# Moving the gate multiply of chunked attention from the attention stage to GpSimd in the branch merge

**Profiler page.** The page is one execution under the profiler, slowest core; times in us unless marked ns, Lnnn a source line. Parts: engine busy times, 40 slices in busy tenths (PEclk is TensorE's granted clock), DMA queues, the critical chain, the costliest instruction groups (busy, mean ns, idle before and its releaser), DMA issues. The chain is left out here.

```text
span 3477.4 us, 62113 instructions
## 1 busy us (share of the span) xinstructions
PE 3078.4 (89%) x23542; PEld 2556.9 (74%) x23542; DVE 1812.6 (52%) x3217; ACT 1286.5 (37%) x2648; POOL 650.1 (19%) x563
## 2 busy tenths in 40 slices
PE   6998798894999998969927999999999969979799
PEld 5776797684999995648725888878888846658687
DVE  5555343072555554655454578566676546643333
ACT  4222333152444445851042332342323347740132
POOL 0000000061233330023243223243232211100000
PEclk8999899996999998989968999999999979989899
DMA  3211775253233333126444322353223261144543
GB/s 116 73 60 60 232 232 176 75 158 109 91 131 130 131 121 101 69 90 208 148 146 133 106 76 67 115 172 122 88 76 94 91 195 49 30 179 154 199 142 118
DMA packets 300047, 423.12 MB, mean 122 GB/s; under 512 B 42032, under 2 KB 193456, under 8 KB 294448
## 3 DMA queue, kind: packets, MB, share of 16 engines
q1 hardware_dynamic: 249232, 379.68, 33.2%
q10 hardware_dynamic: 50592, 40.38, 3.7%
HBM read 270.56 MB, written 149.42 MB: 121 GB/s over the span
## 5 line engine op out<-in xcount | busy, mean ns | idle before, releaser
L106 PE MATMUL pj_pp<-h_hi,pj_whi 128*128 128x512 f32 x1344 | 525.7, 391 | 32.4 <-DVE pj_wlo L2775 26.0
L107 PE MATMUL pj_pp<-h_lo,pj_whi 128*128 128x512 f32 x1344 | 524.4, 390 | 0.0
L108 PE MATMUL pj_pp<-h_hi,pj_wlo 128*128 128x512 f32 x1344 | 524.3, 390 | 0.0
L106 PEld LDWEIGHTS pj_pp<-h_hi,pj_whi 128*128 128x128 f32 x1344 | 253.3, 188 | 86.4 <-issue 34.4
L108 PEld LDWEIGHTS pj_pp<-h_hi,pj_wlo 128*128 128x128 f32 x1344 | 253.1, 188 | 52.9
L107 PEld LDWEIGHTS pj_pp<-h_lo,pj_whi 128*128 128x128 f32 x1344 | 253.3, 188 | 52.5
L2712 ACT CAST pj_whi<-pj_raw 128x512 fp32r<-128x512 f32 x240 | 149.0, 622 | 350.8 <-PE pj_pp L108 320.8
L2775 DVE TENSOR_TENSOR pj_wlo<-pj_raw,pj_whi 128x512 fp32r<-128x512 f32 x240 | 228.1, 952 | 89.9 <-ACT pj_whi L2712 80.8
L106 PE MATMUL pc_pp<-h_hi,pc_whi 128*128 128x512 f32 x384 | 151.9, 396 | 20.2 <-DVE pc_wlo L327 19.9
L107 PE MATMUL pc_pp<-h_lo,pc_whi 128*128 128x512 f32 x384 | 150.5, 392 | 0.0
L108 PE MATMUL pc_pp<-h_hi,pc_wlo 128*128 128x512 f32 x384 | 150.4, 392 | 0.0
(11 more groups left out here) (341 smaller groups left out, 7287.8 us busy)
## 6 DMA issues: line engine op xcount, KB each, us to landing
pj_raw<-in_w_second SPq DMA_DIRECT2D x192, 256.0 KB, 2.9
ds_pk<-scratch_pack SPq DMA_DIRECT2D x32, 1280.0 KB, 7.7
scratch_pack<-rp_out SPq DMA_DIRECT2D x32, 512.0 KB, 2.7
scratch_sig_fm<-pj_ob SPq DMA_DIRECT2D x64, 256.0 KB, 2.1
mb_sg<-scratch_sig_fm SPq DMA_DIRECT2D x16, 1024.0 KB, 7.6
scratch_qkv_fm<-pc_acc SPq DMA_DIRECT2D x12, 1024.0 KB, 4.9
rp_fm<-scratch_qkv_fm SPq DMA_DIRECT2D x96, 128.0 KB, 2.9
n_x<-in_x SPq DMA_DIRECT2D x16, 512.0 KB, 4.2
```

The source lines that it names most:

```text
L106: nc.tensor.matmul(out, ah, bh, start=(first and i == 0), stop=False)
L107: nc.tensor.matmul(out, ah, bl, start=False, stop=False)
L108: mm = nc.tensor.matmul(out, al, bh, start=False, stop=(last and i == n - 1))
```

**Old kernel.**

| what | value |
|---|---|
| time, median of 3 runs | 3479.45 us (3477.7 to 3488.21) |
| profiled execution | 3479.45 us, its span 3477.4 us, mean granted clock 0.94 |
| busy | PE 3078.4 us (89%), DVE 1812.6 (52%), ACT 1286.5 (37%), POOL 650.1 (19%) |
| attention stage `ca` | last output store issued at 3070.30 us |
| TensorE waiting in `ca` for staged keys (L1889 for L1956) | 31.1 us in 11 waits, the longest 22.3 us |
| gate multiply in `ca` (L1985) | 32 times, 13.6 us in all |
| gate loads in `ca` (L2093) | 16 times, 256 KB each |
| merge stage `mb` | first DMA issued at 3073.90 us |
| loads of attention output in `mb` | issued at 3075.06 to 3077.83 us; the last, 1024 KB, landed 23.0 us after its issue |
| DMA in `mb`, 3078 to 3098 us | 386 to 399 GB/s; 80 GB/s in 3098 to 3102, 11 GB/s in 3102 to 3106 |

**Reference program.**

```python
att = chunked_rel_attention(q, k, v, rel_bias[l])                 # 8 heads x 64 = 512 features
y_att = jnp.einsum('bsc,cd->bsd', att * jax.nn.silu(z_att), w_att_out[l])
...
y_conv = jnp.einsum('bsc,cd->bsd', gb * vconv * jax.nn.silu(z_conv), w_conv_out[l])
m = jax.nn.sigmoid(g_att) * y_att + jax.nn.sigmoid(g_conv) * y_conv
x = x + jnp.einsum('bsd,de->bse', m, w_out[l])
```

**Modification.** The gate multiply leaves `attention`. The attention output goes to DRAM ungated, and `merge_branches` loads both it and `z_fm` (four more loads of 1024 KB, into the buffer of the high part), and GpSimd multiplies them, group by group, before ScalarE and VectorE split the product. The gate loads of `attention` fall away. In `merge_branches` the weights of the second feature tile are now asked for after the first sigmoid gates instead of ahead of them.

```diff
@@ attention, finish (VectorE)
-                if gb is not None:
-                    pair = slice(2 * half, 2 * half + 2)
-                    dve.wait_ge(gate_in[s], 16 * u + 16 + START)
-                    dve.wait_ge(half_done[half], t + 1 + START)
-                    ins = nc.vector.tensor_tensor(ob[s][:, pair, :], ob[s][:, pair, :], gb[s][:, pair, :], ALU.mult)
-                    ins.then_inc(normed[s] if half else half_gated, 1)
-                elif half:
+                if half:
                     dve.wait_ge(half_done[half], t + 1 + START)
                     dve.sem_inc(normed[s], 1)
@@ attention, tile (ScalarE)
-                        if m == 0 and g == 0 and gb is not None:
-                            t, u, s = now[0:3]
-                            act.dma_start(gb[s][:], gate_fm[:, :, bass.ds(t * P, P)].rearrange("m p t -> p m t")).then_inc(
-                                gate_in[s], 16)
@@ merge_branches, SyncE
-            def next_w(i):
-                sp.wait_ge(w_lo, i + 1 + START)
-                sp.wait_ge(c_lo, GROUPS + START)
-                load_w(sp, i + 1)
-
             def step(i, more):
+                if more:
+                    sp.wait_ge(w_lo, i + 1 + START)
+                    sp.wait_ge(c_lo, GROUPS + START)
+                    load_w(sp, i + 1)
                 sp.wait_ge(m_done, i + 1 + START)
                 sp.wait_ge(c_lo, GROUPS + START)
                 sp.dma_start(out[i], yb[:]).then_inc(stored, 16)
...
             for g in G:
                 sp.dma_start(az[g], att_fm[:, :, cols[g]].rearrange("m p t -> p m t")).then_inc(a_in[g], 16)
-            next_w(0)
+                sp.dma_start(ahi[:, :, cols[g]].bitcast(F32), z_fm[:, :, cols[g]].rearrange("m p t -> p m t")).then_inc(
+                    a_in[g], 16)
             sp.wait_ge(a_lo, GROUPS + START)
             load_sig(sp, 0)
-            step(0, True)
-            with sp.Fori(1, KT - 1) as i:
-                next_w(i)
+            with sp.Fori(0, KT - 1) as i:
                 step(i, True)
@@ merge_branches, GpSimd and ScalarE
+        @block.gpsimd
+        def _(pool):
+            for g in G:
+                pool.wait_ge(a_in[g], 32 + START)
+                nc.gpsimd.tensor_tensor(az[g], az[g], ahi[:, :, cols[g]].bitcast(F32), ALU.mult).then_inc(gated, 1)
...
-                act.wait_ge(a_in[g], 16 + START)
+                act.wait_ge(gated, g + 1 + START)
                 nc.scalar.copy(ahi[:, :, cols[g]], az[g]).then_inc(a_hi, 1)
```

More of the change, by code:

```diff
@@ L1741, in attention @@
 def attention(nc, name, consts, load_tile, n_kt, bias_of, bias_shape, load_bias, sink_rows, lanes, shapes, span, out,
-              ahead_load=None, gate_fm=None):
+              ahead_load=None):
     key_tile, value_at = lanes
@@ L1768, in attention @@
         ob = [c.sb(f"ob{s}", [P, PAIRS, P]) for s in S]
-        gb = [c.sb(f"gb{s}", [P, PAIRS, P]) for s in S] if gate_fm is not None else None
         bank = 512 if n_kt * P <= 512 else 1024
@@ L1796, in attention @@
         half_done = c.sems("half_done", 2)
-        half_gated = c.sem("half_gated")
-        gate_in = c.sems("gate_in", 2)
         stored = c.sems("stored", 2)
@@ L2949, in _, with merge_branches @@
                 step(u, T4)
-def merge_branches(nc, att_fm, yconv, w_att, w_conv, sig, out):
+def merge_branches(nc, att_fm, z_fm, yconv, w_att, w_conv, sig, out):
     K4 = 4
@@ L2971, in merge_branches @@
         c_in = c.sems("c_in", GROUPS)
+        gated = c.sem("gated")
         a_hi = c.sem("a_hi")
@@ L3298, in build, with chunk_attention @@
     if stage("ca"):
-        chunk_attention(nc, d, qk_fm, v_rows, z_fm, att_fm)
+        chunk_attention(nc, d, qk_fm, v_rows, att_fm)
     if stage("merge"):
-        merge_branches(nc, att_fm, yconv_fm, d["w_att2"], d["w_conv2"], sig_fm, m_fm)
+        merge_branches(nc, att_fm, z_fm, yconv_fm, d["w_att2"], d["w_conv2"], sig_fm, m_fm)
     if stage("final"):
         final_output(nc, m_fm, d["w_out2"], x1, d["final_norm"], out)
-def chunk_attention(nc, d, qk_fm, v_rows, z_fm, out):
+def chunk_attention(nc, d, qk_fm, v_rows, out):
     def load_tile(sp, t, qr, kr, vr, sem):
@@ L3315, in chunk_attention @@
               lambda sp, bias: sp.dma_start(bias[:], d["rel_bias"]), None,
-              (lambda m: m, lambda m, g: HD * (2 * m + g)), (4, 4, 512), (5, TILES - 1, 0), out,
-              gate_fm=z_fm)
+              (lambda m: m, lambda m, g: HD * (2 * m + g)), (4, 4, 512), (5, TILES - 1, 0), out)
 def window_attention(nc, d, rope_fm, rows, out, ahead_load):
```

**Effect.** Change in run time: +0.68%.

| what | before | after |
|---|---|---|
| time, median of 7 runs | 3482.84 us | 3504.36 us |
| ratio of the times | | 1.0068, 95% interval 1.0049 to 1.0087: 23.7 us slower, between 17 and 30 |
| profiled execution | 3479.45 us, its span 3477.4 us | 3508.20 us, its span 3506.3 us |
| attention: from the issue of its bias load to the merge's first DMA issue | 2795.42 to 3073.90: 278.5 us | 2807.25 to 3078.39: 271.1 us |
| merge: first DMA issue to the issue of the first sigmoid gates (all low parts done) | 33.0 us | 54.0 us |

A low part is what VectorE's subtraction leaves of a tensor when its high part is taken off. So the merge's start costs 24.7 us, attention gives some back, and what comes behind the first store is as it was. In these two traces attention begins 11.8 us later after the change; that is in stages whose code is untouched, and the last experiment deals with it.

A forecast was written before the change was run, and what follows sets the result against it. Attention was taken as bound by a TensorE-ScalarE chain, the merge's start as wholly on the path. 3479.45 + 18.4 (14.5 loads and multiply, 3.9 weights) - 5.5 = about 3492.5 us, range 3485 to 3499.

The forecast's parts named there:

- Attention's saving: Attention's tile boundaries: key copy starts about 0.4 us earlier, 10 to 15 times, plus 0.5 us; some 5.5 us saved.
- The half microsecond at the last store: End of attention: without the gate multiply the last store goes out 0.5 us sooner.
- The strongest counter-case: Attention: gate multiply on the chain everywhere, 32 times 0.53 us, 17 us back, near 3481 us; within 0.3% given 0.30.
- The loads: Merge start: four more megabyte loads on full DMA engines (387 GB/s) put off the last group by 10.8 us.
- The multiply on GpSimd beside VectorE: Merge start: about 5.2 us after the last load, then high and low parts; low parts end 14.5 us later, loads included.
- the slowing of GpSimd by VectorE: Merge start: VectorE's work at the same time could slow GpSimd, adding a few microseconds; no chance of its own.
- The other risk named: Merge start: TensorE's clock, 0.5 there, could stay low through longer waits, adding a few microseconds; no chance of its own.
- The late second weights: Merge, behind the sigmoid gates: transfer 1.4, ScalarE 1.05, VectorE 1.23 us, some 3.9 us that were hidden before.

The follow-up runs named there:

- the last experiment: The kernel before with one edit in the merge: second weights asked for after the first sigmoid gates; ratio to before 1.0006 (0.9983 to 1.0028).

**Why the prediction was wrong: two engines that block each other.**

The forecast was 13 us slower (3492.5 us, range to 3499). Measured were 3504.36 us, 23.7 us slower by the ratio (17 to 30). The direction was right and the size was not. Of the 11.9 us between 3492.5 and 3504.36, 3.4 are no step of the forecast: it started from 3479.45 us, the median of three runs, and over seven the kernel before took 3482.84. By the traces the rest is 6.5 us too little for loads and multiply together, 2.1 us too much given back by attention, and 0.2 us the other way for the weights.

**The main cause of the slowdown** is the merge's start, which cannot be hidden: from its first DMA issue to its first store it took 71.8 us instead of 47.1, 24.7 us more. Taken apart by kernels that did one part alone: the four extra loads of the gate cost 9.0 us (with the loads and no multiply the low parts, VectorE's subtractions, were done after 42.0 us, before the change after 33.0), the multiply on GpSimd another 12.0 (54.0 us), and the second weights asked for late 3.6 us. Attention without its gate multiply gives back 3.4 us. 24.7 - 3.4 = 21.3 us, inside the measured interval.

**Attention's saving, forecast 5.5 us: the place right, the size too large.** With the gate removed and nothing put in its place the kernel took 3478.13 us against 3482.82 (between 9 us faster and 0.3 us slower). The traces give 3.4 us: behind the normalisation of the third tile the rest of attention took 225.2 us in both kernels with the multiply and 222.1 to 222.2 in the six without it, and the tile before adds 0.3 us. The forecast took 0.4 us off each tile boundary, nearly the whole of the multiply's 0.43. The boundaries show 0.2 or 0.3 us (0.21 in the rows of one), since the wait for the normalisation's end stays behind as 0.24 us of idle time. The half microsecond at the last store came as forecast. The strongest counter-case, all 32 multiplies on the chain and 17 us back, did not come: ten tiles of the loop went from 17.04 to 16.84 us each.

**The loads, forecast 10.8 us of DMA: right.** The DMA engines were full 35.5 us into the merge instead of 25.0. Of the 10.5 us, 9.0 reach the low parts.

**The multiply on GpSimd beside VectorE: the step that failed.** The forecast put a single 5.2 us behind the last load and let ScalarE and VectorE follow at their old pace, 14.5 us for loads and multiply together; measured were 21.0. The duration was even over-estimated: alone the multiply takes 4.49 us. What was missing is that it cannot run beside VectorE's subtractions of two SBUF tensors. In the trace the two engines alternate, 2.28 + 4.4 = 6.7 us a turn, and three subtractions show 6.64 to 6.67 us. When GpSimd has finished, VectorE ends the one that was held and still has three to do. Two kernels tell this from the rival of heavy DMA traffic: with the multiply but without the extra loads the subtractions still took 5.7 us, one of them while DMA moved 9 GB/s, and with the extra loads but no multiply all took 2.3 us. With the multiply moved to VectorE, and the loads kept, all took 2.3 us too. The forecast named the slowing of GpSimd by VectorE as a risk of a few microseconds. GpSimd was held too (its last multiply took 6.63 us), but it was VectorE's backlog that came last, and what the multiply cost beyond its own 4.49 us was 7.5 us. The other risk named, a low clock of TensorE at the start of the merge, came (0.55 over its first 32 us, 0.76 before) and shows no cost: the first gated product started right behind the split of the second weights, not behind TensorE, and from the first store to the end the times are 356.1 and 356.4 us.

The Trainium skill, "SBUF — State Buffer", section "Who interferes with whom", says that a VectorE instruction with two SBUF inputs contends with a GpSimd instruction that reads SBUF, and that the pair of ports which the two share is an exclusive lock. The trace agrees: each stretched row ends 2.15 or 4.4 us after the other engine's instruction, about the time that it takes alone (2.28 and 4.49). The Trainium skill's "GPSIMD Engine Reference", section 3.1, gives 4497 ns and 2293 ns for a two-input add of 2048 float32 elements on GpSimd and VectorE; the multiply alone was 4.49 us here and the subtraction 2.28 to 2.29. Applied to this kernel, the rule puts each multiply in line with a subtraction under way, and each subtraction with a multiply. In the trace three of the eight subtractions and three of the four multiplies were held.

**The late second weights, forecast 3.9 us: right.** They measured 3.6 and 3.7: with the old order back in the changed kernel 68.2 instead of 71.8 us to the first store (3.6), and with the new order in the kernel before 50.8 instead of 47.1 (3.7).

**What stays open.** In the profiled executions the untouched stages ahead of attention ended 11.8 us later after the change. Most of it, 9.1 us, arises in one untouched stage. That stage was 485 to 489 us long in three of eight traces, with a granted clock of 0.86 to 0.89 in 80 us near its start, and 494 to 499 in five, with 0.69 to 0.80 there. The kernel before with nothing but the weights' order changed is among the five and yet timed within 0.06% of before, its executions spread over 31 us with the mean granted clock from 0.940 to 0.930. It is therefore at least in part scatter. But all eight executions of the changed kernel lie at 0.931 to 0.935, and whether a few microseconds go with the change is not settled. The 7.5 us of the exclusion are a difference between two kernels, and no kernel was run that keeps everything else and takes only the exclusion away.

**What to carry to other kernels.**

Work given to GpSimd is not free beside VectorE: where VectorE reads two SBUF tensors at that time, as here, add the durations instead of overlapping them, and look for VectorE rows in the neighbourhood that would be stretched. Before work is moved from a stage where it fills idle time to the start of a stage where everything waits, compare what it costs at each place; here 3.4 us of 13.6 us busy time were on the path in attention, and 21.0 us came back at the merge's start. Before a saving is read from two traces, compare it stretch by stretch with a third: 4.2 of the 7.3 us seen here lay in the first tiles, and most of that was the clock. A load order that looks like tidying (weights after gates) can put a split on the path; the timeline of the first iteration shows it, here 3.6 us.

**What the runs showed of the hardware.**

- A stretched duration is a wait: VectorE's subtraction of 128x2048 took 2.28 us alone, 5.69 beside a multiply of 3.60 and 6.66 beside one of 4.49.
- GpSimd multiplied a 128x2048 float32 tensor by itself in 3.60 us and by another tensor in 4.49 (one undisturbed row each).
- Removing an instruction of 0.43 us from a queue gained 0.21 us, because the instruction behind it then waited 0.24 us for the end of the one ahead.
- The same 64x256 scores took 1.23 us at a granted clock of 0.50 and 0.74 at 0.96. The moment at which TensorE's clock rose in attention moved its first tiles (bias load to the normalisation of the third) between 49.0 and 53.3 us over eight traces.
- One untouched stage took 485 to 489 us in three traces and 494 to 499 in five, with a granted clock of 0.86 to 0.89 or 0.69 to 0.80 in 80 us near its start.
